# One weight tile in six multiplied as raw fp32 in layer 1, and four output blocks opened together in layer 0

### What does this kernel compute?

```python
def conv_ffn(h, buf, w_up, conv_w, conv_b, w_down):
    T = h.shape[1]
    u = h @ w_up
    ue = jnp.concatenate([buf.astype(u.dtype), u], axis=1)
    c = ue[:, 0:T] * conv_w[0]
    for j in range(1, CONV_W):
        c = c + ue[:, j:j + T] * conv_w[j]
    c = c + conv_b
    g, val = jnp.split(c, 2, axis=-1)
    y = (jax.nn.silu(g) * val) @ w_down
    return y, ue[:, -(CONV_W - 1):]
...
    for layer in range(DEPTH):
        h = rmsnorm(x, norm_mix[layer])
        ...  # layer 0: gated linear attention; layer 1: window attention over shared K/V
        x = x + y
        y, b = conv_ffn(rmsnorm(x, norm_ffn[layer]), ...)
        x = x + y
```

### Which lines change?

In layer 1, the fourth up tile of each chunk (blocks k = 6 and 7) is neither rounded nor split. TensorE multiplies the raw fp32 tile by a scaled fp32 copy of the activation, `XCF`, one fp32 product where there were three fp32r ones; ScalarE makes `XCF` in two extra copies before the first chunk. The tile takes no slot in the ring of `w_hi`. In layer 0, the down projection runs the first two tiles of each of the output blocks 0 to 3, then the third tiles of all four, and then blocks 4 to 7 as before; the order of the tiles in memory follows, the first two tiles of a block are now freed by `tile_used`, and the roundings and remainders up to the twelfth tile come ahead of the loop over output blocks.

```diff
+NATIVE_UP = (3,)
+NATIVE_K = [k for k in range(KT) if k // 2 in NATIVE_UP]
+NATIVE = {_t + _j for _t in UP1 for _j in NATIVE_UP}
...
+DN_GROUP, DN_EARLY = 4, 2 * KT
+
+
+def dn_tile(m, j):
+
+    if m < DN_GROUP:
+        return T_DN + (2 * m + j if j < 2 else 2 * DN_GROUP + m)
+    return T_DN + 3 * m + j
...
-HSLOT, _, HPREV = slot_plan(HI_SLOTS)
+HSLOT, _, HPREV = slot_plan(HI_SLOTS, NATIVE)
...
             if n < T_KV:
-                return late_full, L_DN + (n - T_DN) // 3 + 1
+                m, j = DN_PLACE[n]
+                return (late_full, L_DN + m + 1) if j == 2 else (tile_used, 2 * m + j + 1)
...
         def wait_tile(pe, n):
-            pe.wait_ge(w_lo_p if pool_takes(n) else w_lo_v, LO_COUNT[n])
+            if n in NATIVE:
+                pe.wait_ge(w_in[SLOT[n]], 16 * USE[n])
+            else:
+                pe.wait_ge(w_lo_p if pool_takes(n) else w_lo_v, LO_COUNT[n])
...
+            for m in range(DN_GROUP):
+                late_wait(pe, L_DN + m)
+                down_blocks(pe, m, 0)
+                down_blocks(pe, m, 1)
+            for m in range(DN_GROUP):
+                down_blocks(pe, m, 2)
+            for m in range(DN_GROUP, KT):
+                late_wait(pe, L_DN + m)
+                for j in range(3):
+                    down_blocks(pe, m, j)
+
+        def down_blocks(pe, m, j):
+
+            n = dn_tile(m, j)
+            wait_tile(pe, n)
+            for b in range(DN_BLOCKS[j]):
+                k = 8 * j + b
+                if m == 0:
+                    pe.wait_ge(y_lo, k + 1)
+                c = slice(128 * b, 128 * b + 128)
+                for a, (w, y) in enumerate(((WH, YH), (WH, YL), (WL, YH))):
+                    mm = pe.matmul(PS[:, late_bank(L_DN + m), 0:N0], w[SLOT[n] if w is WL else HSLOT[n]][:, c], y[:, k, :],
+                                   start=k == 0 and a == 0, stop=k == FT - 1 and a == 2)
+            if j == 2:
                 mm.then_inc(late_full, 1)
+            else:
+                mm.then_inc(tile_used, 1)
...
+            round_to(act, T_DN + 3 * DN_GROUP - 1)
             for m in range(KT):
                 act.wait_ge(late_free, L_DN + m + 1)
...
+            rest_to(v, T_DN + 3 * DN_GROUP - 1)
             for m in range(KT):
                 add_x(v, m, L_DN + m)
...
+                if k in NATIVE_K:
+                    act.activation(XCF[:, NATIVE_K.index(k), :], XC[:, k, :], ACT.Copy, scale=NW[:, c:c + 1])
                 act.activation(XCH[:, k, :], XC[:, k, :], ACT.Copy, scale=NW[:, c:c + 1]).then_inc(xch, 1)
...
-                for a, (x, w) in enumerate(((XCH, WH), (XCH, WL), (XCL, WH))):
-                    mm = pe.matmul(PS[0:N1, b, :], x[:, k, :], w[SLOT[n] if w is WL else HSLOT[n]][:, wc], start=k == 0 and a == 0,
-                                   stop=k == KT - 1 and a == 2)
+                if n in NATIVE:
+                    mm = pe.matmul(PS[0:N1, b, :], XCF[:, NATIVE_K.index(k), :], WRAW[SLOT[n]][:, wc], start=k == 0,
+                                   stop=k == KT - 1)
+                else:
+                    for a, (x, w) in enumerate(((XCH, WH), (XCH, WL), (XCL, WH))):
+                        mm = pe.matmul(PS[0:N1, b, :], x[:, k, :], w[SLOT[n] if w is WL else HSLOT[n]][:, wc],
+                                       start=k == 0 and a == 0, stop=k == KT - 1 and a == 2)
```

More of the change, by code:

```diff
@@ L91, with slot_plan @@
 NATTC = A_SINK + N_OWN + KVH + 1
-def slot_plan(slots):
+NATIVE_UP = (3,)
+NATIVE_K = [k for k in range(KT) if k // 2 in NATIVE_UP]
+NATIVE = {_t + _j for _t in UP1 for _j in NATIVE_UP}
+def slot_plan(slots, skip=frozenset()):
     slot, use, prev, held, fills = [], [], [], {}, {}
@@ L102, in slot_plan @@
                 ring, turn = list(range(len(ring), there)) + ring[turn:] + ring[:turn], 0
+        if n in skip:
+            slot.append(None)
+            use.append(None)
+            prev.append(None)
+            continue
         s = ring[turn]
@@ L110, in slot_plan @@
     return slot, use, prev
+DN_GROUP, DN_EARLY = 4, 2 * KT
[3 more added lines that the diff above has]
+    return T_DN + 3 * m + j
+DN_PLACE = {dn_tile(_m, _j): (_m, _j) for _m in range(KT) for _j in range(3)}
 SLOT, USE, PREV = slot_plan(RAW_SLOTS)
-HSLOT, _, HPREV = slot_plan(HI_SLOTS)
+HSLOT, _, HPREV = slot_plan(HI_SLOTS, NATIVE)
 def pool_takes(n):
     return T_AO <= n < T_F1 - 2
-LO_COUNT = []
+HI_COUNT, LO_COUNT = [], []
 for _n in range(NTILES):
-    LO_COUNT.append(sum(pool_takes(_m) == pool_takes(_n) for _m in range(_n + 1)))
+    HI_COUNT.append(sum(_m not in NATIVE for _m in range(_n + 1)))
+    LO_COUNT.append(sum(pool_takes(_m) == pool_takes(_n) and _m not in NATIVE for _m in range(_n + 1)))
 def width(n):
-    if T_DN <= n < T_KV and (n - T_DN) % 3 == 2:
+    if T_DN <= n < T_KV and DN_PLACE[n][1] == 2:
         return 128 * DN_BLOCKS[2]
@@ L309, in build @@
         Y1L = [sb(f"gated1_lo{s}", [128, 2, N1], F32R) for s in range(2)]
+        XCF = sb("x_own_scaled", [128, len(NATIVE_K), N1])
         RT = sb("rstd_rows", [N1, 4])
@@ L400, in used @@
             if n < T_KV:
-                return late_full, L_DN + (n - T_DN) // 3 + 1
+                m, j = DN_PLACE[n]
+                return (late_full, L_DN + m + 1) if j == 2 else (tile_used, 2 * m + j + 1)
             if n < T_AQ:
                 return late_full, L_KV + n - T_KV + 1
-            return tile_used, n - T_AQ + 1
+            return tile_used, DN_EARLY + n - T_AQ + 1
         def late_bank(u):
@@ L429, in round_to @@
                 m = next_round[0]
+                next_round[0] += 1
+                if m in NATIVE:
+                    continue
                 act.wait_ge(w_in[SLOT[m]], 16 * USE[m])
@@ L454, in round_to @@
                 act.activation(WH[HSLOT[m]][:, 0:width(m)], WRAW[SLOT[m]][:, 0:width(m)], ACT.Copy).then_inc(w_hi, 1)
-                next_round[0] += 1
         def rest_to(e, n, on_pool=False):
@@ L460, in rest_to @@
                 m = next_rest[on_pool]
-                if pool_takes(m) == on_pool:
-                    e.wait_ge(w_hi, m + 1)
+                if pool_takes(m) == on_pool and m not in NATIVE:
+                    e.wait_ge(w_hi, HI_COUNT[m])
                     w = width(m)
@@ L1332, in ffn0_pool @@
                 rest_to(pool, T_UP + t + 7, True)
-            rest_to(pool, T_DN + 6, True)
+            rest_to(pool, T_DN + 3 * DN_GROUP - 1, True)
             for m in range(KT):
@@ L1544, in att_act @@
             round_to(act, T_AO + 6)
-            act.wait_ge(tile_used, KT)
+            act.wait_ge(tile_used, DN_EARLY + KT)
             act.activation(QR[:, 512:D], PS[0:N1, Q_BANKS[1], :], ACT.Copy).then_inc(q_rows, 1)
@@ L1641, in att_dve @@
                     x_parts(v, 0)
-                    v.wait_ge(tile_used, 2 * KT)
+                    v.wait_ge(tile_used, DN_EARLY + 2 * KT)
                 v.tensor_tensor(XT[:, c], XT[:, c], PS[0:N1, AO_BANKS[f], :], ALU.add).then_inc(x_rows, 1)
@@ L1781, in u_full @@
         def u_full(e, i):
-            e.wait_ge(tile_used, UP1[i] + 4 - T_AQ)
+            e.wait_ge(tile_used, DN_EARLY + UP1[i] + 4 - T_AQ)
         def y_used(e, i):
-            e.wait_ge(tile_used, DN1[i] + 2 - T_AQ)
+            e.wait_ge(tile_used, DN_EARLY + DN1[i] + 2 - T_AQ)
         def tile1(i, j):
@@ L2072, in weight_tiles @@
         for j in range(3):
-            put(T_DN + 3 * m + j, d[:, 8 * j:8 * j + DN_BLOCKS[j]])
+            put(dn_tile(m, j), d[:, 8 * j:8 * j + DN_BLOCKS[j]])
     put(T_KV, blocks(w_kv[:, 0:KVH * HD]))
```

### What did one profiled run look like?

The page is one execution under the profiler, slowest core; times in us unless marked ns, Lnnn a source line. Parts: engine busy times, 40 slices in busy tenths (PEclk is TensorE's granted clock), DMA queues, the critical chain, the costliest instruction groups (busy, mean ns, idle before and its releaser), DMA issues.

```text
span 602.3 us, 11989 instructions; the slowest of 8 cores (595.1 to 602.3 us)
## 1 busy us (share of the span) xinstructions
PE 564.2 (94%) x3736; PEld 491.7 (82%) x3736; DVE 443.8 (74%) x748; ACT 342.8 (57%) x590; POOL 171.8 (29%) x307
## 2 busy tenths in 40 slices
PE   3999999999999999999999999999999998869973
PEld 2999998988899999999999999997665655535542
DVE  3769628778786679999999666454523689999994
ACT  5675425335455576766766465447334675757643
POOL 4100400231201235555555201117600024252431
PEclk9999999999999999999999999999655999997998
DMA  8936521110223995555544355449930699996400
GB/s 189 316 133 205 167 72 67 71 46 26 72 106 92 308 344 185 172 168 173 172 158 159 97 193 178 162 180 274 298 137 0 163 323 344 331 337 222 167 2 28
DMA packets 30782, 102.94 MB, mean 171 GB/s; under 512 B 3678, under 2 KB 6142, under 8 KB 30720
## 3 DMA queue, kind: packets, MB, share of 16 engines
q1 hardware_dynamic: 30064, 100.84, 51.4%
q0 software_dynamic: 512, 1.31, 0.7%
q10 hardware_dynamic: 144, 0.02, 0.0%
HBM read 100.33 MB, written 1.95 MB: 170 GB/s over the span
## 4 chain that ended last, share of the span: by engine, by line
PE 77%; DVE 9%; issue 6%; POOL 3%; ACT 2%; DMA 1%; SPq 0%; DVEq 0%; ACTq 0%; POOLq 0%
PE ps L479 32%; PE ps L1205 11%; PE ps L633 8%; PE ps L1371 4%; DVE w_lo L464 4%; POOL conv_out L1975 3%; PE ps L1744 3%; PE ps L1154 2%; PE ps L522 2%; DVE conv_out L1873 1%; PE ps L1505 1%; PE ps L1506 1%; ACT w_hi L454 1%; DMA w_raw<-in_w_tiles 1%; PE ps L674 1%
## 5 line engine op out<-in xcount | busy, mean ns | idle before, releaser
L464 DVE TENSOR_TENSOR w_lo<-w_raw,w_hi 128x1024 fp32r<-128x1024 f32 (+1 forms) x178 | 210.2, 1212 | 5.7 <-ACT w_hi L454 5.4
L454 ACT ACTIVATE w_hi<-w_raw 128x1024 fp32r<-128x1024 f32 (+1 forms) x184 | 182.9, 1036 | 16.8 <-PE ps L479 10.8
L479 PE MATMUL ps<-x_act_hi,w_hi 128*128 128x274 f32 x488 | 142.6, 292 | 0.4 <-DVE x_act_lo L1264 0.4
L479 PE MATMUL ps<-x_act_lo,w_hi 128*128 128x274 f32 x488 | 141.8, 291 | 0.0
L479 PE MATMUL ps<-x_act_hi,w_lo 128*128 128x274 f32 x488 | 141.5, 290 | 0.0
L479 PEld LDWEIGHTS ps<-x_act_lo,w_hi 128*128 128x128 f32 x488 | 92.6, 190 | 0.1
L479 PEld LDWEIGHTS ps<-x_act_hi,w_hi 128*128 128x128 f32 x488 | 92.0, 189 | 0.7 <-issue 0.6
L479 PEld LDWEIGHTS ps<-x_act_hi,w_lo 128*128 128x128 f32 x488 | 92.1, 189 | 0.0
L1975 POOL TENSOR_SCALAR conv_out<-up_cols,conv_taps 128x82 f32<-128x82 f32 x42 | 33.9, 820 | 118.3 <-DVE up_cols L1917 118.3
L1205 PE MATMUL ps<-gated_hi,w_hi 128*128 128x274 f32 x176 | 51.0, 290 | 0.0
L1205 PE MATMUL ps<-gated_lo,w_hi 128*128 128x274 f32 x176 | 50.9, 289 | 0.0
(11 more groups left out here) (329 smaller groups left out, 1181.5 us busy)
## 6 DMA issues: line engine op xcount, KB each, us to landing
w_raw<-in_w_tiles SPq DMA_DIRECT2D x176, 512.0 KB, 6.7
w_raw<-in_w_tiles SPq DMA_DIRECT2D x8, 384.0 KB, 3.2
x_act<-in_x_act SPq DMA_DIRECT2D x8, 137.0 KB, 4.1
x_hist<-in_x_hist SPq DMA_DIRECT2D x8, 127.0 KB, 6.0
consts<-in_consts SPq DMA_DIRECT2D x1, 731.0 KB, 10.7
sample_state<-in_state_gla SPq DMA_DIRECT2D x1, 512.0 KB, 6.1
out_gla_p<-prompt_state_new SPq DMA_DIRECT2D x1, 512.0 KB, 3.1
out_gla_s<-sample_state_new SPq DMA_DIRECT2D x1, 512.0 KB, 4.0
```

Source lines behind the costliest of these rows:

```text
L454: act.activation(WH[HSLOT[m]][:, 0:width(m)], WRAW[SLOT[m]][:, 0:width(m)], ACT.Copy).then_inc(w_hi, 1)
L464: e.tensor_tensor(WL[SLOT[m]][:, 0:w], WRAW[SLOT[m]][:, 0:w], f32(WH[HSLOT[m]][:, 0:w]), ALU.subtract)\
L479: mm = pe.matmul(out, w[SLOT[n] if w is WL else HSLOT[n]][:, c], x[:, k, cols], start=k == 0 and a == 0, stop=k == KT - 1 and a == 2)
```

### How fast was the old version?

| | |
|---|---|
| time, median of 3 (lowest to highest) | 602.5 us (601.63 to 647.42) |
| time of the profiled execution | 603.88 us |
| span of its slowest core; of all cores | 602.3 us; 595.1 to 602.3 us |
| busy share: TensorE, VectorE, ScalarE, GpSimd | 94%, 74%, 57%, 29% |
| weight tiles loaded | 176 of 512 KB, 8 of 384 KB |
| layer 0's down projection | 336.7 to 403.9 us |
| layer 1's feed-forward, from its first up product | from 476.1 us to the end |

### What did the forecast say?

The prediction took VectorE to bound layer 1's feed-forward. Eight chunk periods gave 8.8 us, less 3, plus 1 for the end, written as a 6.5 us gain, with layer 0 zero: 596 us, range 590.5 to 601.5.

### Did it help?

The kernel now needs 1.3% less time.

The changed kernel takes 594.1 us (median of 4, 593.24 to 594.47) where the kernel before takes 602.4 us beside it: ratio 0.987, 95% interval 0.985 to 0.989. It is faster by 1.3%. One of the four executions of the kernel before took 647.42 us; such slow executions came with other kernels here too, and the ratios leave them out.

The account below looks back on a forecast made before the run.

Parts of the forecast that it names:

- Layer 0's part: Layer 0's down projection: TensorE busy 9.00 of 9.00 us at its start, no wait to fill; gain counted as zero.
- The cost of the fp32 product: Layer 1's native up tile: fp32 costs some 0.88 us at 512 columns, where three split products cost 0.72.
- My 9.4 us: TensorE's work in a layer 1 chunk after the change: it gains 0.3 us and stands at about 9.4.
- A chunk can shrink by about 1.1 us, not 1.2: Layer 1's feed-forward chunk, about 10.5 us before: VectorE, TensorE and DMA limits allow about 1.1 us less.
- three limits lay near 9.3 us: Layer 1 chunk: VectorE about 9.2 us with its gaps, TensorE about 9.4, DMA tiles 9.2.
- It costs 2 to 3 us: Layer 1's middle chunk: TensorE's 4.71 us wait and slower clock afterwards, no longer hidden by slack, cost 2 to 3 us.
- 8.8 less 3 plus 1: Total gain: eight chunk periods give 8.8 us, less 3, plus 1 for the end; written as 6.5 us.
- The two extra copies ahead of the first chunk: Extra copies before layer 1's first chunk: predicted to cost under 0.5 us.

### Why was the prediction right, and which terms were off?

**The main cause: VectorE set the pace of layer 1's chunks, and it has one weight remainder of 1.2 us less in each.** Shown three ways. Between two of its copies of transposed rows VectorE works with gaps of only 0.31 and 0.17 us, and the chunk went from 10.49 to 9.27 us, by the 1.22 us of one remainder. With a subtraction of the same 1.22 us put where each remainder had been, and everything else of the change kept, the chunk is 10.49 us again and the kernel takes 601.99 us, ratio 0.9993 to before. And with TensorE relieved of 0.8 us for each chunk, by two fp32r products for the fp32 one, the chunk stays at 9.27 us. ScalarE's missing rounding counts for nothing: it was absent in the run that lost the gain and present in the run that kept it.

**Layer 0's part was rightly counted as zero.** TensorE was busy 9.00 of 9.00 us at the start of the down projection, and is still. That part alone takes 602.75 us against 602.25 us, ratio 1.0001 (0.9985 to 1.0017); the kernel without it takes 594.51 us. A wait that TensorE never shows cannot be filled, and the burst of roundings behind four output blocks that close together stalled nothing: TensorE is busy 58.00 of 58.00 us through that stretch.

**The cost of the fp32 product was right.** I scaled it from 274 columns to 0.88 us at 512, against 0.72 for three split ones; it measures 0.865 against 0.69. TensorE's work for a chunk is then 18 split up products, 12 down ones, two fp32 ones and the transposes: 30 of 0.23, two of 0.865 and about 0.25, near 8.9 us, still under VectorE's 9.27. My 9.4 us for it was too high, as I added the extra cost to TensorE's busy time of 9.14 us, and busy time counts the overlap of its records as work; by the distance of starts the chunk before needed 36 products of 0.23 us and the transposes, 8.5 us.

**"A chunk can shrink by about 1.1 us, not 1.2" was off.** It shrank by 1.2 us, the whole remainder. I held that three limits lay near 9.3 us. Only VectorE's is met. TensorE's is lower at full clock. The DMA's is close but not met: the last tiles land before 560 us; from 560 to 570 us the DMA engines move nothing, and the chunk is the same 9.27 us there as at 500 us, where they move 344 GB/s. While they run they keep up, at 3.15 MB for 9.27 us, or 339 GB/s, and they are full (share 0.98), so they had little left to give.

**"It costs 2 to 3 us" at the middle one of the eleven chunks was the larger miss.** The mechanism is real, the size was not. ScalarE changes its order there and takes the convolution's activation ahead of the row copy, TensorE waits 4.13 us for that copy, and its granted clock falls after the wait (0.66 of full speed from 538 to 543 us). The products end late, the row copy waits for them, and VectorE waits for what ScalarE does next. Timelines of ScalarE and of VectorE after, core 7:

```profile
547.24 0.69 ACT L1868 ACTIVATE up_rows<-ps,rstd_rows 82x512 f32<-82x512 f32 x1 [1.04 <-PE ps L1792]
547.82 0.33 ACT L1880 ACTIVATE gated_hi<-conv_out 128x164 fp32r<-128x164 f32 x1
```

```profile
548.25 0.33 DVE L1985 TENSOR_TENSOR gated_lo<-conv_out,gated_hi 128x164 fp32r<-128x164 f32 x1 [0.94 <-ACT gated_hi L1880]
```

That wait of 0.94 us lengthens this chunk to 10.30 us, and the next has 9.49. Both together exceed two ordinary ones by 1.25 us; before, 10.73 and 10.41 (on most cores) exceeded two of 10.49 by 0.16. So the change loses 1.1 us there, and not 2 to 3. The long wait itself is not new (4.71 us before); what is new is only the 0.94 us at its end that reach VectorE. TensorE's pace decides this chunk. With two fp32r products in place of the fp32 one, one core did the same work, from the end of that wait to the next row copy, in 8.69 us at a mean granted clock of 0.80 and another in 9.46 us at 0.73; their middle chunks took 9.49 and 10.27 us.

With the measured terms eight chunks at 1.2 us give 9.6 us, less 1.1 for the middle one; the first chunk gives another 0.8 (9.37 to 8.61 us between the first two copies), which makes 9.3, near the 9.1 us measured on the slowest cores. My terms were 8.8 less 3 plus 1, which is 6.8 us and not the 6.5 that I wrote. Both misses, on the shrinking chunk and on the middle one, ran the same way, so the forecast of 596 us came out 1.9 us too slow. The medians differ by 8.3 us, since the slowest core also moves with where it begins layer 1's feed-forward. The two extra copies ahead of the first chunk take 0.25 us of ScalarE each; what they cost the kernel was not measured by itself.

**TensorE is close behind.** On the four cores of die 0 the mean granted clock was 0.81 from about 546 to 580 us, between the levels of 1.2 and 2.4 GHz, and two of their chunks took 10.0 to 10.2 and 10.3 us in place of 9.49 and 9.27: there the fp32 products do cost time. With two fp32r products in place of the fp32 one, a core at the same 0.81 took 9.50 and 9.28 us. The lower clock did not set the profiled end, since the slowest core, on the other die at full clock, ends at 592.5 us and die 0 at 591.1 us or earlier. Before, the same cores showed 1.00 in those stretches.

### What carries over to other kernels?

An engine can set the pace with an average share of 74%, below TensorE's 94%: take one stretch of one repeat and look for the engine whose gaps are smallest, here about half a microsecond in 10. For TensorE count starts and not busy time: after the change it shows busy 9.85 of 10 us, more than VectorE's 9.50, and is still not the limit at full clock. Moving work from the engine that sets the pace to one with room paid here at the full price of the instruction removed, down to the other engine's own time for a repeat; close to it, a lower clock of that engine makes it the limit, as it did here on one die. It is an argument from the timeline, and was not tried, that the place matters: VectorE does two remainders while GpSimd works and then still waits 0.39 us for it, and to remove one of these would only have made that wait longer. A reordering that is to hide a wait needs a wait in the trace; where the row shows none, count zero.

### What did the runs show that I had not expected?

The mean granted clock of 0.81 is no mixture of a few halved stretches: it stands the same in every window from 552 to 580 us, and a split product of 512 columns is then issued every 0.262 us where it is every 0.230 us at full clock. The Trainium skill, TensorE: Matmul & The Clock Gate, section "Seeing it yourself", tells of a limit on peak current that takes a whole die to 13/16 of the clock, 81.2%. The four cores of die 0 after the change agree with that figure and that reach. With layer 1's part alone, only cores 0 and 1 were at 0.81 and cores 2 and 3 of the same die at 1.00; with two split products it was cores 4 and 5 alone. By these records it can hold two cores of a die and leave the other two. It stands in the profiles of all four kernels whose layer 1 was changed, and in neither of the two whose layer 1 was as before. Yet through layer 0's down projection all eight cores showed 1.00, before and after the change, with TensorE busy 58.00 of 58.00 us; why it starts was not tried.

The place of the first copy of transposed rows varies between the cores of one run by about as much as the change gives: 478.3 to 485.7 us before, 475.5 to 484.5 us with layer 1's part alone. It goes with the granted clock in the attention (0.53 from 437 to 470 us on the slowest core before, 0.90 on the two fastest with layer 1's part alone). In each of the six profiles the slowest core had the lowest clock there (0.53 to 0.56), so a difference of two spans is to be read chunk by chunk before it is put down to a change.
